# A two-layer hybrid decoder trunk: triangle products on a softplus split in two f32r halves, and an output projection that takes the last head pair's tiles last

### What does this kernel compute?

```python
z = einsum('bhqd,bhkd->bhqk', qa[q0:q1], ka[:q1]) * scale
log_not = where(strict, log_sigmoid(-z), 0.0)
rest = cumsum(log_not, axis=3, reverse=True) - log_not
a_w = where(strict, exp(log_sigmoid(z) + rest), 0.0)
...
s = einsum('bhqd,bhkd->bhqk', qb[q0:q1], kb[:q1]) * scale
s = s + c[q0:q1, None] - c[None, :q1]
p = softmax(where(causal, s, -inf))
...
return concatenate([o_sb, o_fox], axis=-1) @ w_out
```

### What was edited?

The softplus tile is split: ScalarE copies its masked value to f32r (`sp_hi`, in the memory of `qk_hi`), VectorE subtracts (`sp_lo`, in `qk_lo`), and the triangle product becomes two f32r products with a triangle `tri_r` that ScalarE copies once. The product with -1 of the later tiles (L600) stays float32. The first unit of the output projection is written by `out_first`: it starts when three head pairs are split, takes k tiles 3 and 7 last, and waits ahead of 3 for the last pair. The other seven units are written out rather than looped.

```diff
+        tri_r = sb("tri_r", [P, P], F32R)
+        sp_hi, sp_lo = qk_hi, qk_lo
...
             for r in range(QT):
                 turn_v(r)
+            pe.wait_ge(tri_ready, 1)
...
-                pe.wait_ge(sp_masked, c + 1)
+                pe.wait_ge(sp_low, c + 1)
+                for part in (sp_hi[g % 2], sp_lo[g % 2]):
+                    nc.tensor.matmul(z[:, 0:stick_cols(g)], tri_r[:, :], part[:, 0:stick_cols(g)],
+                                     start=False, stop=True, skip_group_check=True)
                 if s > 0:
                     pe.wait_ge(stick_ready, c + 1)
-                nc.tensor.matmul(z[:, 0:stick_cols(g)], neg_tri[:, :], softplus[g % 2][:, 0:stick_cols(g)],
-                                 start=False, stop=True, skip_group_check=True)
...
-            pe.wait_ge(o_split, 3 * NH // 2)
-            with pe.Fori(0, 2) as i:
-                for j in range(4):
-                    product(n1 + 4 * i + j, j, DK, X, False)
+            pe.wait_ge(o_split, 3 * NH // 2 - 3)
+            out_first(n1, X)
+            for m in range(1, DK):
+                product(n1 + m, m % RING, DK, X, False)
...
         def attn_act(act, ph, split, tail, root, X, A):
+            act.wait_ge(consts2, 2)
+            nc.scalar.activation(tri_r[:, :], neg_tri[:, :], ACT.Copy).then_inc(tri_ready, 1)
...
+                w = stick_cols(g)
+                act.wait_ge(sp_masked, c + 1)
+                nc.scalar.activation(sp_hi[g % 2][:, 0:w], softplus[g % 2][:, 0:w], ACT.Copy).then_inc(sp_high, 1)
                 if first and g == 0:
                     for r in range(QT, 2 * QT, 2):
                         v_turned_out(act, r, copy)
...
+                dve.wait_ge(sp_high, c + 1)
+                nc.vector.tensor_tensor(sp_lo[g % 2][:, 0:w], softplus[g % 2][:, 0:w], sp_hi[g % 2][:, 0:w],
+                                        ALU.subtract).then_inc(sp_low, 1)
                 if first and g == 0:
                     for r in range(QT + 1, 2 * QT, 2):
                         v_turned_out(dve, r, nc.vector.tensor_copy)
...
+            def out_first(n, rhs):
+
+                pe.wait_ge(lo_ready, n + 1)
+                pe.wait_ge(drained, n - RING + 1)
+                for k in (0, 1, 2, 4, 5, 6, 3, 7):
+                    if k == 3:
+                        pe.wait_ge(o_split, 3 * NH // 2)
+                    blk = slice(k * P, (k + 1) * P)
+                    for w, v in TERMS:
+                        for bank, c0, cols, t0 in halves(False):
+                            mm = nc.tensor.matmul(psum[0][:, bank, c0:c0 + cols], w[0][:, blk], rhs[v][:, k, t0:t0 + cols],
+                                                  start=(k == 0 and w is w_hi and v == 0),
+                                                  stop=(k == 7 and w is w_lo))
+                mm.then_inc(unit_done, 1)
```

More of the change, by code:

```diff
@@ L310, in trunk @@
         c_high = sem("c_high")
+        tri_ready = sem("tri_ready")
+        sp_high = sem("sp_high")
+        sp_low = sem("sp_low")
         c_low = sem("c_low")
@@ L509, in o_firsts, with attn_pe @@
                 "p a b t -> p a (b t)")
-        def attn_pe(pe, ph, product, sums, X, A):
+        def attn_pe(pe, ph, product, out_first, sums, X, A):
             def group(i, first=False):
@@ L2047, in _ @@
                 elif ph.kind == "attn":
-                    attn_pe(pe, ph, product, sums, X, A)
+                    attn_pe(pe, ph, product, out_first, sums, X, A)
                 else:
```

### Where does the old version spend its time?

One profiled execution on the slowest core, in us unless ns is written; L12 is line 12 of the kernel. 1 busy time (PEld: TensorE's weight loads), 2 busy tenths in 40 slices (PEclk: granted clock), 3 DMA queues, 4 the chain that ended last, 5 costly groups with the idle time before them and its releaser, 6 DMA issues. The chain is left out here.

```text
span 1855.0 us, 33754 instructions
## 1 busy us (share of the span) xinstructions
PE 1819.9 (98%) x13750; PEld 1724.9 (93%) x13750; DVE 1252.0 (67%) x1732; ACT 825.7 (45%) x1310; POOL 60.7 (3%) x160
## 2 busy tenths in 40 slices
PE   7999999999999999999999999999999999999997
PEld 7999999999976669999999999999999988899896
DVE  6857848754456655974865779658567688487574
ACT  4434525533245543452543545425335445254254
POOL 0000000011111110200000000000000000000000
PEclk9999999999999999999999999999999999999999
DMA  5243433345553413242432332434333323244331
GB/s 150 80 122 84 114 92 94 102 121 148 172 152 93 119 32 100 58 114 86 119 103 81 98 108 69 121 85 114 93 90 91 90 70 103 80 114 114 91 98 63
DMA packets 334519, 186.89 MB, mean 101 GB/s; under 512 B 18864, under 2 KB 325104, under 8 KB 334384
## 3 DMA queue, kind: packets, MB, share of 16 engines
q1 hardware_dynamic: 331648, 176.22, 33.9%
q0 software_dynamic: 2608, 8.72, 1.2%
q10 hardware_dynamic: 128, 0.03, 0.0%
HBM read 171.51 MB, written 10.82 MB: 98 GB/s over the span
## 5 line engine op out<-in xcount | busy, mean ns | idle before, releaser
L1788 PE MATMUL pair<-b_hi,w_hi 128*128 128x264 f32 (+1 forms) x1088 | 308.3, 283 | 0.4 <-ACT parts L1049 0.4
L1788 PE MATMUL pair<-b_hi,w_lo 128*128 128x264 f32 (+1 forms) x1088 | 308.4, 283 | 0.0
L1788 PE MATMUL pair<-b_lo,w_hi 128*128 128x264 f32 (+1 forms) x1088 | 307.8, 283 | 0.0
L1760 PE MATMUL pair<-b_hi,w_lo 128*128 128x264 f32 (+1 forms) x1232 | 284.0, 300 | 0.0
L1760 PE MATMUL pair<-b_hi,w_hi 128*128 128x264 f32 (+1 forms) x1232 | 283.9, 300 | 0.0
L1760 PE MATMUL pair<-b_lo,w_hi 128*128 128x264 f32 (+1 forms) x1232 | 283.6, 300 | 0.0
L1314 DVE TENSOR_TENSOR w_lo<-raw_all,w_hi 128x1024 fp32r<-128x1024 f32 x172 | 209.7, 1220 | 102.6 <-ACT w_hi L1025 102.2
L1025 ACT ACTIVATE w_hi<-raw_all 128x1024 fp32r<-128x1024 f32 x172 | 179.2, 1051 | 197.1 <-PE pair L1760 117.5
L1788 PE MATMUL pair<-blocks_hi,w_hi 128*128 128x264 f32 (+1 forms) x816 | 231.6, 284 | 2.0 <-ACT parts L1049 1.1
L1788 PE MATMUL pair<-blocks_lo,w_hi 128*128 128x264 f32 (+1 forms) x816 | 231.6, 284 | 0.0
L1788 PE MATMUL pair<-blocks_hi,w_lo 128*128 128x264 f32 (+1 forms) x816 | 231.1, 283 | 0.0
(11 more groups left out here) (235 smaller groups left out, 3294.1 us busy)
## 6 DMA issues: line engine op xcount, KB each, us to landing
raw_all<-in_w_ffn_in SPq DMA_DIRECT2D x176, 512.0 KB, 3.9
raw_all<-in_w_ffn_out SPq DMA_DIRECT2D x64, 512.0 KB, 3.8
raw_all<-in_w_ffn_out SPq DMA_DIRECT2D x32, 384.0 KB, 3.4
raw_all<-in_w_attn_in SPq DMA_DIRECT2D x24, 512.0 KB, 3.9
qk_dram<-qk_hi POOLq DMA_DIRECT2D x16, 264.0 KB, 2.3
qk_dram<-qk_lo POOLq DMA_DIRECT2D x16, 264.0 KB, 3.8
raw_all<-in_w_attn_out SPq DMA_DIRECT2D x8, 512.0 KB, 4.3
head_v<-v_tok SPq DMA_DIRECT2D x16, 160.0 KB, 2.6
```

The costliest lines, as they stand in the source:

```text
L1760: mm = nc.tensor.matmul(bank_of[:, bank, c0:c0 + cols], w[slot][:, blk], rhs[v][:, k, from_:from_ + cols], start=(k == 0 and w is w_hi and ...
L1788: mm = nc.tensor.matmul(dst, w[slot][:, c0 + kk * P:c0 + (kk + 1) * P], rhs[v][:, kk * w_:(kk + 1) * w_], start=(fresh and kk == 0 and w i ...
```

### What were the times without the change?

| | |
|---|---|
| runs, us | 1858.31, 1854.13, 1857.09 (median 1857.09) |
| profiled execution, us | 1856.72, with a span of 1855.0 from first to last instruction |
| mean granted clock | 0.996 |
| PE busy | 1819.9 us, 98% of the span |
| DVE, ACT, POOL busy | 1252.0 (67%), 825.7 (45%), 60.7 (3%) |
| DMA | 186.89 MB, mean 101 GB/s |
| attention loop | about 532 to 689 us |
| output projection | about 691 to 740 us |

### What was expected?

TensorE was taken as the bound, busy 98% of the program. Loop 7.9 - 2.6 - 1.9 - 0.9 = 2.5 us plus projection 3.9 gave 6.4 off the profiled 1856.72: 1850.3, range 1845.5 to 1855.

### Did it help?

About level: a run takes 0.25% less time than it did.

| | before | after |
|---|---|---|
| median of the runs on one chip, us | 1854.73 (1854.09 to 1858.91, 13 runs) | 1851.86 (1848.63 to 1854.95, 13 runs) |
| profiled execution, us | 1856.72 | 1848.97, with a span of 1847.1 |
| mean granted clock | 0.996 | 0.997 |

The ratio is 0.9975, 95% interval [0.9967, 0.9984], so the changed kernel is faster by 3.0 to 6.1 us. The means differ by 4.6 us (1855.69 and 1851.06) and the medians by 2.9, where 6.4 were forecast. Means and medians part because the executions after stand in groups: five at 1848.6 to 1849.3 with a mean clock of 0.997, seven at 1851.4 to 1852.5 and one at 1854.95 with 0.996 or less. The two profiled executions differ by 7.8.

What follows compares the result with a forecast made beforehand.

Steps and rivals of the forecast that it cites:

- The pair saves 0.99 us in four steps: Triangle product on TensorE: two f32r products replace one float32 product, saving 0.99 us in four steps, 7.9 in 32.
- Ordinary steps keep their cover: Attention loop: the subtraction ends 0.64 us before TensorE wants it in the tightest ordinary step, so these keep their whole saving.
- Step 3 loses 0.87: Head pairs 1 to 3: copies of the previous pair's output wait behind Copy and subtraction; 0.87 us lost each, 2.6 together.
- First pair 1.9, drain 0.9: Loop's start and end: v tile and triangle late, 1.9 us lost; last triangle waits for its subtraction, 0.9 us lost.
- The projection brings 2.46 + 1.48: Head of the output projection: TensorE's 2.46 us idle gap and the 1.48 us of low clock behind it both go.
- The other falls stay as they are: Attention loop: the profiled execution's clock fall at 663 us was taken over unchanged into the sum.
- extra falls of the clock: Rival, chance 0.15: shorter f32r streaming and new stalls bring two or three more falls of 1.5 us; 1853.3 to 1854.8.
- More windows below 1.00: Sign of being wrong in the changed profile: more windows where TensorE's granted clock is under its 2.4 GHz level.
- The median needs no shift: Whole kernel: the runs' median 1857.09 us is within 0.4 of the profiled 1856.72, so the sum stands unshifted.
- the queues: Rival, chance 0.07: Copy and subtraction ahead of the next step's work set each step's pace, 16 us over 32 steps; 1861.
- a pair that saves nothing: Rival, chance 0.03: the f32r pair saves no TensorE time, so the loop has stalls of 3.7 us without savings; 1856.5.
- The case of all work hidden: Rival, chance 0.12: no stalls from Copy and subtraction, so the whole 7.9 and 3.9 us are gained; 1844.9.

Runs made afterwards that it cites:

- e2_proj: The kernel before with only the output projection part of the change and the old float32 triangle; median 1852.05 us, ratio 0.9980.
- e3_added_only: Changed kernel with Copy, subtraction and their waits kept, but the triangle product in float32 as before; median 1854.34 us, ratio 0.9998 to the kernel before.
- e6_twice: Changed kernel with every f32r pair run twice, with a triangle of halves so the sum is the same; median 1858.54 us, ratio 1.0019 to the kernel before.
- e7_pool_copy: Changed kernel with the Copy to f32r on GpSimd, right behind its mask, rather than on ScalarE; median 1848.49 us, ratio 0.9968 to the kernel before.
- e5_no_early: Changed kernel with the old float32 product and no split for g = 2, and for g = 0 and 1 of the first pair; median 1848.68 us.
- r_after: The changed kernel as it is, run again beside the later kernels; median 1852.01 us, ratio 0.9983 to the kernel before.
- e11_narrow_twice: Changed kernel with the f32r pair added twice, with a triangle of halves, in steps 3 and 7 (512 columns) only; median 1853.00 us.
- e4_no_g2: Changed kernel with the old float32 product and no split for g = 2 of every head pair; median 1848.37 us, ratio 0.9965 to the kernel before.
- e8_both: Changed kernel with Copy on GpSimd, and old product without split for g = 2 and the first pair's g = 0 and 1; median 1847.47 us.

### Why the prediction came out as it did

The range held the time and the direction was right; the forecast was 1.6 us low, and its gain of 6.4 is more than twice the 2.9 between the medians and 1.4 times the 4.6 between the means. By its steps:

- **The pair saves 0.99 us in four steps.** Measured 0.99 (table of steps). The rule of half rate (the Trainium skill, Perfetto Trace Analysis, Engine Utilization) would have left nothing; the trace says four cycles a column for float32, two for the pair.
- **Ordinary steps keep their cover.** Right: 0.80 and 0.85 us, 0.64 had been reckoned.
- **Step 3 loses 0.87.** The mechanism was right, both waits are there (0.35 and 0.34 us); a pair shrank by 37.70-36.43 = 1.27 to 1.5 us instead of 1.1, so a step 3 lost 0.71 (1.98-1.27) at most.
- **First pair 1.9, drain 0.9.** The v tile was 0.48 late (forecast 0.56) and the drain waits 0.77 us (forecast 0.9). The first pair to its step 7 took 29.56 before and 29.60 after: with the 1.3 us that its six triangles save, 1.3 lost instead of 1.9. Without falls the loop gained 3.9 us instead of 2.5.
- **The projection brings 2.46 + 1.48.** The gap went wholly and the clock is 1.00 there, as forecast. In the profiled executions 2.46 + 1.37 = 3.8 us of it is there (48.21-46.84 for the units); in the medians e2_proj brought 2.9. The 1.48 was counted as if each execution paid it and no other fall would come in its place; but 24 of 86 executions before have a mean clock of 0.998, that of traces without a fall, and falls cost e2_proj 1.4 us, as much as the kernel before.
- **The other falls stay as they are.** This is the step that failed. The sum was made against one profiled execution with two falls and took one of them over unchanged; the rival "extra falls of the clock" got 0.15. Of the 5.8 us that the times without falls differ by (1853.55 less the mean 1847.8 of the two traces of the changed kernel), falls took back 4.1-1.4 = 2.7. The mean clocks say the same, a little less strongly: 0.9968 over the 86 executions before and 0.9956 over the 24 of the changed kernel, at 1.3 us for each 0.001 some 1.6 us. Another 0.4 us lies outside the traced span (time less span is 1.7 us before and 2.1 after, on the mean). The rival named more falls, on top of a loop that came out better than forecast, and it named a cause, the f32r pairs keeping the array streaming half as long. The changed kernel, e3_added_only and e6_twice bear this out: same splits, same waits, and falls of 3.8, 0.4 and 0.6 us as the product streams f32r once, float32, or f32r twice. It is not the whole of it, as e7_pool_copy shows. The rival's other cause, the new stalls, is refuted as a cause by itself by e3_added_only, which has them, and by e5_no_early, which lacks most of them and falls three times in its trace. More windows below 1.00, which the prediction had put down as a sign of being wrong, are what the second trace of the changed kernel has.
- **The median needs no shift.** It stood at 1857.09 from three executions; in some eighty later ones it is 1854.9. Against that the same 6.4 us would have ended at 1848.5. The error in the base hid more than half of the error in the gain (2.0 of 3.5 us): that the forecast lies only 1.6 us from the measured median is luck.
- **The other rivals.** Nothing of the queues or of a pair that saves nothing showed. The case of all work hidden is refuted by the waits above. The chances of being faster add up to some 0.78 (0.53, 0.12, most of 0.10, a third of 0.15), not to 0.73 at most.

The Trainium skill (TensorE: Matmul & The Clock Gate, Part 1) holds that the array's clock is at half rate by default and that its activity releases it. That fits the changed kernel beside e3_added_only and e6_twice, and the windows warn against reading "activity" off the busy column: 4.00 of 4.00 us busy at 0.50 to 0.60 in e2_proj, r_after, e5_no_early and e11_narrow_twice. Why one execution of the same kernel falls once and another three times stays open.

### What carries over to other kernels?

Where a change makes a product cheaper on TensorE, look at the mean granted clock of many executions before and after, not at one trace: in the kernel before the executions with a mean clock of 0.998 average 1854.0 us and those with 0.995 average 1857.8, 1.3 us for each 0.001, and more falls took back some 1.6 to 2.7 us of what the change gained. Take the length of the changed stretch without falls as the value of the edit, since it repeated to 0.05 us where the whole kernel's time repeated to 0.8, and the falls as a cost that the edit may raise. And do not give every step the faster form: the steps whose added work is in the open (g = 2, and the first pair's start) were better left alone. With the Copy on the idle GpSimd this took the gain from 2.9 to 7.4 us at the median; 2.0 of these 4.5 us stand in the loop's steps (149.21 for 151.16), and the rest is fewer falls and what the traces do not account for.

### What was not expected of the hardware?

- The clock falls to 1.2 GHz while TensorE's records are busy all the time. In the fourteen traces every fall in head pairs 1 to 3 lies in the 4-to-5 step, with the narrow tiles behind the wide ones. That narrowness is the reason was not tested.
- With the product streaming twice as long the falls cost 0.4 to 0.6 us an execution (e3_added_only and e6_twice), with one f32r pair some 4 in the changed kernel and e5_no_early, but 2.7 in e4_no_g2 and 2.1 and 2.2 in e7_pool_copy and e8_both.
- Their number is not fixed: the same kernel had one fall in one trace and three in the other.
- GpSimd casts 512 columns to f32r in 0.61 us, as fast as ScalarE's Copy of 512 columns, 0.63. VectorE's subtraction of 512 columns behind it takes 0.78 instead of 0.68 where it runs beside a GpSimd mask of 0.53 us (timelines of the changed kernel and of e7_pool_copy):

```profile
584.70 0.63 ACT L758 ACTIVATE qk_hi<-v_rows 128x512 fp32r<-128x512 f32 x1
```
```profile
583.88 0.61 POOL L2157 CAST qk_hi<-v_rows 128x512 fp32r<-128x512 f32 x1
584.44 0.53 POOL L2144 TENSOR_SCALAR_AFFINE_SELECT v_rows<-v_rows 128x128 f32<-128x128 f32 x1
...
584.73 0.78 DVE L886 TENSOR_TENSOR qk_lo<-v_rows,qk_hi 128x512 fp32r<-128x512 f32 x1
```
